# A sparse-attention prelude regrouped: two key slices projected inside the recurrence, and projections, compression and the first head's queries in one block

**Trace summary.** One profiled execution on the slowest core, in us unless ns is written; L12 is line 12 of the kernel. 1 busy time (PEld: TensorE's weight loads), 2 busy tenths in 40 slices (PEclk: granted clock), 3 DMA queues, 4 the chain that ended last, 5 costly groups with the idle time before them and its releaser, 6 DMA issues. The chain is left out here.

```text
span 1990.9 us, 22057 instructions
## 1 busy us (share of the span) xinstructions
PE 1742.8 (88%) x8104; PEld 994.4 (50%) x8104; DVE 763.2 (38%) x1907; ACT 431.6 (22%) x1072; POOL 103.2 (5%) x127
## 2 busy tenths in 40 slices
PE   4999997988998999998977887877889899897886
PEld 2655554445666888747323323333358555632332
DVE  5344445473556654454101111011545454221115
ACT  3323222203445000012201101010122340121122
POOL 1100000000000000000000000000000000011110
PEclk8999997989999999998989989999999999898898
DMA  9533234771111622354999999999611223599995
GB/s 374 192 136 117 96 147 175 266 270 62 40 40 52 231 108 85 144 237 164 383 421 426 427 427 427 427 426 425 246 43 69 86 108 160 205 414 424 424 423 213
DMA packets 68055, 474.79 MB, mean 238 GB/s; under 512 B 11359, under 2 KB 12575, under 8 KB 43249
## 3 DMA queue, kind: packets, MB, share of 16 engines
q1 hardware_dynamic: 51200, 398.66, 49.4%
q0 software_dynamic: 15600, 70.61, 9.3%
q10 hardware_dynamic: 1152, 4.19, 0.5%
HBM read 459.53 MB, written 34.11 MB: 248 GB/s over the span
## 5 line engine op out<-in xcount | busy, mean ns | idle before, releaser
L2105 PE MATMUL moe_ps<-moe_up,moe_hg 128*64 128x512 f32 x1536 | 380.9, 654 | 104.4 <-DMA moe_up<-in_exp_gate 42.8
L2105 PEld LDWEIGHTS moe_ps<-moe_up,moe_hg 128*64 128x64 f32 x1536 | 132.8, 150 | 349.0 <-issue 348.7
L490 PE MATMUL hg_proj<-hT,hg_w 128*128 128x512 f32 x384 | 171.6, 605 | 6.1 <-DMA hg_w<-in_w_hg 6.1
L2142 PE MATMUL moe_ps<-moe_down,moe_midT 128*64 128x512 f32 x720 | 162.7, 601 | 15.6 <-DMA moe_down<-in_exp_down 15.0
L2195 ACT ACTIVATE moe_sig<-moe_ps 128x512 f32<-128x512 f32 (+1 forms) x32 | 15.7, 490 | 545.0 <-PE moe_ps L2105 545.0
L2224 DVE COPY moe_midT<-moe_ps 128x512 f32<-128x512 f32 (+1 forms) x32 | 17.8, 557 | 273.1 <-PE moe_ps L2114 273.1
L490 PEld LDWEIGHTS hg_proj<-hT,hg_w 128*128 128x128 f32 x384 | 73.0, 193 | 94.9 <-issue 87.5
L2234 DVE SCALAR_TENSOR_TENSOR moe_res<-moe_ps,moe_route_slot_share,moe_gain 128x512 f32<-128x512 f32 x64 | 45.1, 746 | 162.3 <-PE moe_ps L2142 162.1
L2142 PEld LDWEIGHTS moe_ps<-moe_down,moe_midT 128*64 128x64 f32 x720 | 54.0, 138 | 103.7 <-issue 102.3
L2180 ACT ACTIVATE moe_hg<-moe_ps,mod,scale_ffn 128x128 f32<-128x128 f32 x248 | 89.9, 467 | 49.1 <-PE moe_ps L2088 49.1
L2216 DVE TENSOR_TENSOR moe_mid<-moe_sig,moe_ps 128x512 f32<-128x512 f32 (+1 forms) x32 | 17.7, 555 | 161.0 <-PE moe_ps L2105 158.2
(11 more groups left out here) (409 smaller groups left out, 2520.8 us busy)
## 6 DMA issues: line engine op xcount, KB each, us to landing
moe_down<-in_exp_down SPq DMA_DIRECT2D x45, 2048.0 KB, 29.0
moe_up<-in_exp_up SPq DMA_DIRECT2D x32, 2048.0 KB, 27.8
moe_up<-in_exp_gate SPq DMA_DIRECT2D x32, 2048.0 KB, 29.2
moe_up<-in_exp_in SPq DMA_DIRECT2D x32, 2048.0 KB, 33.8
rest_w<-in_mod_rest POOLq DMA_DIRECT2D x16, 1536.0 KB, 7.3
hg_w<-in_w_hg SPq DMA_DIRECT2D x32, 512.0 KB, 3.6
rest_w<-in_mod_rest POOLq DMA_DIRECT2D x8, 2048.0 KB, 8.5
xn<-in_w_merge SPq DMA_DIRECT2D x32, 512.0 KB, 4.4
```

The source lines that it names most:

```text
L490: last = pe.matmul(proj[bank][:, :], w[s][:, kc, :], k.hT[:, kc, :], start=(kc == 0), stop=(kc == KC - 1))
L2105: last = pe.matmul(self.up_ps[u][e * SLOTS:(e + 1) * SLOTS, :], self.hg[m % 2][:, kc, e * SLOTS:(e + 1) * SLOTS], w[:, kc, :], start=(kc = ...
L2142: last = pe.matmul(self.res_ps[side][e * SLOTS:(e + 1) * SLOTS, :], self.midT[:, f, e * SLOTS:(e + 1) * SLOTS], w[e][:, f, side * 512:(sid ...
```

**Timings so far.**

- median of 3 runs: 1993.25 us (1984.94 to 2000.85)
- the profiled execution: 1992.76 us, span 1990.9 us
- busy in the span: PE 1742.8 us (88%), DVE 763.2 (38%), ACT 431.6 (22%), POOL 103.2 (5%)
- granted clock, mean: 0.945

**Computes.**

```python
h = _layer_norm(x) * (1 + sc1[:, None]) + sh1[:, None]
proj = h @ w_in[l] + b_in[l]
(hq, hf, hi, hg, nq, kc, vc, ks, vs, kw, vw, ngate, mg_h, mg_n) = jnp.split(proj, split_idx, axis=-1)
o_h = _hgrn2(hq, hf, hi, lb_all[l])                       # reshapes left out
o_h = _rms_norm(o_h) * hg_norm_w * jax.nn.sigmoid(hg)
o_n = _nsa(nq, kc, vc, ks, vs, kw, vw, ngate, ...)
...
def step(S, xs):                                          # in _hgrn2, per chunk of 32 tokens
    q_n, dec_n, u_n = xs
    o_n = jnp.einsum('bhcd,bhde->bhce', q_n, S)
    S = dec_n[..., None] * S + u_n
    return S, o_n
...
def _compress(kv, pos, w1, b1, w2):                       # blocks of 32 tokens, stride 16
    sub = kv.reshape(B, G, ns, CMP_STRIDE, d)
    blocks = jnp.concatenate([sub[:, :, j:ns - r + 1 + j] for j in range(r)], axis=3)
    blocks = (blocks + pos).reshape(B, G, ns - r + 1, CMP_BLOCK * d)
    return jax.nn.silu(blocks @ w1 + b1) @ w2
```

**Change tried.** The recurrence gets the two PSUM banks of its projections from outside. After the last head's state updates, and before its outputs, TensorE projects key slices 0 and 1 into them; SyncE then loads slices 2 and 3. The blocks of projections and of compression become one: it starts with ScalarE evicting slices 0 and 1, and puts the compression's products behind the value projections and two halves of the gate products between its steps. The position sums of the second half go into the buffers of the key slices. The block ends with the first head's query projection. Queries, then compression weights, then the first two bias tables are loaded in it. The attention block starts with the scores and two parts of the second head's query projection.

```diff
-def recurrence(k, gate, squares, first_slices, rest, send_next):
+def recurrence(k, gate, squares, first_slices, rest, key_slices, proj):
...
-        proj = k.banks(ctx, "hg_proj", 2)
...
-                send_next(sp)
+                key_slices.send(sp)
+                for s in range(2):
+                    sp.wait_ge(S["keys_projected"], s + 1)
+                    sp.dma_start(key_slices.w[s], k.i["w_kv"][2 + s]).then_inc(key_slices.loaded[s], 16)
...
                 scores_and_updates(HEADS - 1, False)
+                for s, read in enumerate(("g_kept", "v_kept")):
+                    pe.wait_ge(S[read], HEADS)
+                    pe.wait_ge(key_slices.loaded[s], 16)
+                    for kc in range(KC):
+                        last = pe.matmul(proj[s][:, :], key_slices.w[s][:, kc, :], k.hT[:, kc, :], start=(kc == 0), stop=(kc == KC - 1))
+                    last.then_inc(S["keys_projected"], 1)
                 outputs(HEADS - 1)
...
-def key_values(k, kvT, v_tok, gates, k_cmp, v_cmp, rest, ahead, gate, squares, send_next):
...
+def key_values(k, kvT, v_tok, gates, k_cmp, v_cmp, rest, ahead, gate, squares, queries, q_projected, pair, send_tables):
...
+        parts = k.sb(ctx, "cmp_parts", [P, 2 * P])
+        front = k.sb(ctx, "cmp_front", [P, 2, GROUPS, NS])
+        pre = k.sb(ctx, "cmp_pre", [P, 2, NB])
+        sig = k.sb(ctx, "cmp_sig", [P, 2, NB])
+        ps = pair
         psv = k.banks(ctx, "kv_psv", 2)
         psg, = k.banks(ctx, "kv_psg", 1)
         norm = HeadNorm(k, ctx, gate, squares)
+        cmp_ps, turned_ps = k.banks(ctx, "cmp_ps", 2)
+        out_k, out_v = norm.ps, pair[1]
         wv_loaded = k.sem(ctx, "kv_wv_loaded")
+        first_v = [kvT[:, 2 * s:2 * s + 2, :].rearrange("p g t -> p (g t)").rearrange("p (j l) -> p j l", l=SUB) for s in range(2)]
+        second_v = [w[s].rearrange("p k j -> p (k j)").rearrange("p (j l) -> p j l", l=SUB) for s in range(2)]
...
                 sp.dma_start(ahead.pos[:], k.i["cmp_pos"].rearrange("s d l -> d s l")).then_inc(ahead.pos_loaded, 16)
-                for it in range(1, 4):
-                    for s in range(2):
-                        sp.wait_ge(projected, it * 2 + (s - 1))
-                        sp.dma_start(w[s], w_kv[it * 2 + s]).then_inc(w_loaded[s], 16)
+                for j in range(4, 8):
+                    sp.wait_ge(S["projected"], j - 3)
+                    sp.dma_start(w[j % 2], w_kv[j]).then_inc(w_loaded[j % 2], 16)
+                queries.send(sp)
                 for s in (1, 0):
                     if s == 0:
                         sp.wait_ge(norm.turned, HEADS)
-                    sp.dma_start(ahead.w1[s], w_cmp[s].rearrange("(l d) h -> d l h", d=P)).then_inc(ahead.w1_loaded[s], 16)
-                sp.dma_start(ahead.w2[:], k.i["w_cmp2"].rearrange("s h d -> h s d")).then_inc(ahead.w2_loaded, 16)
+                    sp.dma_start(w1[s], w_cmp[s].rearrange("(l d) h -> d l h", d=P)).then_inc(w1_loaded[s], 16)
+                sp.dma_start(w2[:], k.i["w_cmp2"].rearrange("s h d -> h s d")).then_inc(w2_loaded, 16)
+                send_tables(sp)
...
-                def feature_major(it, s, first):
-                    pe.wait_ge(w_loaded[s], it * 16 + 16)
-                    if not first:
-                        pe.wait_ge(kept, it * 2 + (s - 1))
+                def feature_major(j):
+                    s = j % 2
+                    pe.wait_ge(w_loaded[s], j // 2 * 16 + 16)
+                    pe.wait_ge(S["kept"], j - 1)
                     for kc in range(KC):
                         last = pe.matmul(ps[s][:, :], w[s][:, kc, :], k.hT[:, kc, :], start=(kc == 0), stop=(kc == KC - 1))
-                for s in range(2):
-                    feature_major(0, s, True)
+                def gate_products(chunks):
+                    for c in chunks:
+                        for kc in range(KC):
+                            last = pe.matmul(psg[:, c * 24:(c + 1) * 24], k.hT[:, kc, c * P:(c + 1) * P], wv[:, kc, 4 * P:NV],
+                                             start=(kc == 0), stop=(kc == KC - 1))
+                    return last
                 for j in range(2, 8):
-                    feature_major(j // 2, j % 2, False)
+                    feature_major(j)
                     norm.turn(pe, j - 2)
                 for h in (HEADS - 2, HEADS - 1):
                     norm.turn(pe, h)
                 pe.wait_ge(wv_loaded, 16)
                 for c in range(TC):
                     if c >= 2:
-                        pe.wait_ge(v_kept, c - 1)
+                        pe.wait_ge(S["v_kept"], c - 1)
                     for kc in range(KC):
                         last = pe.matmul(psv[c % 2][:, :], k.hT[:, kc, c * P:(c + 1) * P], wv[:, kc, 0:4 * P],
                                          start=(kc == 0), stop=(kc == KC - 1))
-                    last.then_inc(v_projected, 1)
-                for c in range(TC):
-                    for kc in range(KC):
-                        last = pe.matmul(psg[:, c * 24:(c + 1) * 24], k.hT[:, kc, c * P:(c + 1) * P], wv[:, kc, 4 * P:NV],
-                                         start=(kc == 0), stop=(kc == KC - 1))
-                last.then_inc(g_projected, 1)
+                    last.then_inc(S["v_projected"], 1)
+                for s in range(2):
+                    pe.wait_ge(w1_loaded[s], 16)
+                pe.wait_ge(S["placed"], 4)
+                for half, source in ((0, first_v), (1, second_v)):
+                    for l in range(SUB):
+                        for s in range(2):
+                            last = pe.matmul(cmp_ps[s * 64:(s + 1) * 64, half * P:(half + 1) * P], source[s][:, :, l], w1[s][:, half * SUB + l, :],
+                                             start=(l == 0), stop=(l == SUB - 1), skip_group_check=True)
+                last.then_inc(S["products_done"], 1)
+                gate_products(range(2))
+                pe.wait_ge(S["parts_kept"], 1)
+                for half in range(2):
+                    last = pe.transpose(turned_ps[:, half * P:(half + 1) * P], parts[:, half * P:(half + 1) * P], k.const("ident"))
+                last.then_inc(S["parts_turned"], 1)
+                gate_products(range(2, TC)).then_inc(S["g_projected"], 1)
+                pe.wait_ge(S["act_ready"], 1)
+                pe.wait_ge(w2_loaded, 16)
+                pe.wait_ge(norm.bank_free, HEADS + 1)
+                pe.wait_ge(S["kept"], 8)
+                pe.matmul(out_k[:, 0:NB], w2[:, 0, :], pre[:, 0, :], start=True, stop=True)
+                for g in range(GROUPS):
+                    last = pe.matmul(out_v[0:N_CMP, g * P:(g + 1) * P], pre[:, 1, g * N_CMP:(g + 1) * N_CMP], w2[:, 1, :],
+                                     start=True, stop=True)
+                last.then_inc(S["out_done"], 1)
+                pe.wait_ge(queries.loaded[0], 16)
+                for kc in range(KC):
+                    last = pe.matmul(pair[0][:, :], queries.w[0][:, kc, :], k.hT[:, kc, :], start=(kc == 0), stop=(kc == KC - 1))
+                last.then_inc(q_projected, 1)
...
-                norm.begin_scalar(act)
                 for j, (plane, at) in enumerate(((0, 40), (1, 41), (2, 42), (3, 43), (4, 44), (5, 45), (6, 48), (7, 49))):
-                    act.wait_ge(projected, j + 1)
-                    act.activation(kvT[:, plane, :], ps[j % 2][:, :], ACT.Identity, bias=k.col("b_in", at)).then_inc(kept, 1)
-                    norm.scale(act, j)
-                act.wait_ge(g_kept, 1)
+                    if j >= 2:
+                        act.wait_ge(S["projected"], j - 1)
+                    act.activation(kvT[:, plane, :], ps[j % 2][:, :], ACT.Identity, bias=k.col("b_in", at)).then_inc(S["kept"], 1)
+                    if j == 1:
+                        norm.begin_scalar(act)
+                        norm.scale(act, 0)
+                    if j:
+                        norm.scale(act, j)
+                act.wait_ge(S["products_done"], 1)
...
+                dve.wait_ge(S["kept"], 8)
+                dve.wait_ge(ahead.pos_loaded, 16)
+                for half, out in ((1, second_v), (0, first_v)):
+                    for s in range(2):
+                        pos = ahead.pos[:, s, half * SUB:(half + 1) * SUB].unsqueeze(1).broadcast_to([P, GROUPS * NS, SUB])
+                        dve.tensor_tensor(out[s], first_v[s], pos, ALU.add).then_inc(S["placed"], 1)
+                    dve.drain()
                 for c in range(TC):
                     rest.multiply_second(dve, 3 + HEADS + c)
-                    dve.wait_ge(v_projected, c + 1)
-                    dve.tensor_tensor(v_tok[:, c, :], psv[c % 2][:, :], v_bias[:], ALU.add).then_inc(v_kept, 1)
+                    dve.wait_ge(S["v_projected"], c + 1)
+                    dve.tensor_tensor(v_tok[:, c, :], psv[c % 2][:, :], v_bias[:], ALU.add).then_inc(S["v_kept"], 1)
...
                         turn(h, u)
                         step(scores, h, s, u + 3)
```

(135 more changed lines are left out.)

**After the run.** The kernel now needs 1.0% less time.

The changed kernel took 1971.42 us (median of 4 runs, 1969.46 to 1976.49); the kernel before, run on the same chip, 1996.2 us (4 runs, 1984.94 to 2000.85). The ratio is 0.9897 with a 95% interval of 0.9861 to 0.9933, that is 13 to 28 us of the 1996. The two profiled executions, 1992.76 and 1976.49 us, differ by 16.3.

A forecast was written before the change was run, and what follows sets the result against it. Between the last state updates and first attention scores, TensorE was taken to set the end, with holes. Gains of 14 + 11, and 1 us from the first head's reordered projections, summed to 26 us: predicted 1967 us, range 1957 to 1982.

The forecast's parts named there:

- the likeliest case of the forecast: Whole kernel: faster by over 1%, chance 0.7; within 1% had 0.26 and slower by over 1% had 0.04.
- Two slices in the hole behind the updates: After the last state updates: two slices, 14.06 us, fill TensorE's 10.48 us idle; third slice starts 16 us earlier.
- Longer waits in the value projections: Value projections: evictions follow modulation groups that come by DMA, so waits grow by about 2 us.
- Waits for the norm's bank: Ahead of the values: some 2 us of new waits, because VectorE still multiplies three modulation groups first.
- From the values to the scores: Nearer the scores: placed-keys wait and one block boundary go, gates fill waits, queries run at full clock; 13 us gained.
- the queries at full clock: First head's query projection, before the scores: runs at full clock, one part of the 13 us gain.
- The stages behind: After the stretch: run unchanged and shift; 1 us more from the first head's reordered projections.
- The way to slower: Denser DMA queue delivers 14 groups 9.6 us apart; compression and queries end at 480.8, 6.5 us later, 2000 us in all.
- the forecast of 425 to 433: Last modulation group's multiplication, before at 439.99: put near 425 to 433 us, still ahead of the compression's need.

**Why the prediction was right, and where its sum was off.**

The forecast was faster, 1967 us with a range of 1957 to 1982, from a sum of 26 us; the kernel took 1971.42 against 1996.2, ratio 0.9897 (0.9861 to 0.9933). It is faster, and whether by over 1%, the likeliest case of the forecast, the interval leaves open. The main cause is the removal of TensorE's waits between the recurrence's last state updates and the first attention scores: this stretch fell from 159.6 to 142.7 us, and its waits from 32.1 to 18.9. Both halves of the change carry it. With the two key slices in the recurrence alone the stretch took 149.2 us, with the merged block alone 149.8.

The sum was 9 us too large all the same. That the medians differ by 24.8 us, close to 26, is luck: the four runs before spread from 1984.94 to 2000.85, the profiled pair differs by 16.3, and larger sets of the kernel before had medians of 1991.48 (11 runs) and 1992.99 us (8 runs). Two terms carry most of the error, each by 3.6 us: the loss in the value projections was put too small, and the gain behind them too large.

- **Two slices in the hole behind the updates.** Expected: they fill it, the outputs run at a higher clock, the third slice starts 16 us earlier and the values 14. (The prediction's own figures, 351.4 us before and 334.4 after, give 17.) Measured: 17.1 and 13.1, each from the end of the updates. Right. The chain of 15 VectorE operations on the state took 6.2 us (318.80 to 324.99), and VectorE's work ahead of it makes the rest of the 10.5 us that TensorE was held; two slices of 7.0 us each, which need nothing from it, cover that. The Trainium skill, in "TensorE: Matmul & The Clock Gate", section "Part 1: The HAM clock gate (the "warmup" mystery)", says that the slow clock is the default and that activity lifts it. The trace agrees: the granted clock from the updates' end to the block's end was 0.59 with the hole and 1.00 with the slices in it.
- **Longer waits in the value projections.** A term that was mis-sized: expected a loss of 2 us, measured 5.6 (32.3 to 37.9 us). Of these 3.3 are the longer wait (6.25 us for 2.95) and 2.5 are clock: the two value tiles behind that wait took 16.50 us for 14.00. The prediction had the mechanism: VectorE evicts a value tile only after it has multiplied a modulation group of 1.5 MB, the groups come by DMA, and in the denser block a group landed in 8.4 us for 7.3. It priced the wait too low and the clock behind it at nothing. With the eviction put ahead of the group, and all transfers kept, the wait fell to 1.52 us, the two tiles took 14.00, the stretch 136.1 and the kernel 1965.84 us (ratio 0.9860, 0.9836 to 0.9884). With the groups' loads left out instead, the wait was 0.52. So most of the loss needs both, a late group and an eviction queued behind it. In "Trainium Kernel Development and Optimization", section "Key Constraints", the Trainium skill says that transfers from the queues of SyncE, ScalarE and GpSimd share 16 DMA engines and interleave. The trace agrees: the groups go by GpSimd's queue and the key slices by SyncE's, and with the groups' loads left out the slices landed in 3.4 us for 5.1.
- **Waits for the norm's bank** (the PSUM bank in which the recurrence's output is turned, which VectorE frees between two groups). Expected: 2 us more. Measured: 8.5 for 4.6, so 3.9 more, inside the 13.1 above. Without the groups' loads they were 4.6 again: that much is VectorE's own work, and the lateness of the data the rest.
- **From the values to the scores.** The other mis-sized term: expected a gain of 13 us, measured 9.4 (38.6 to 29.2). The 6.1 us wait for the keys with their positions added went, since these sums now run on VectorE during the values; the gates filled 2.1 us of waits; one block boundary (0.9) went; the compression's products ran at full clock (7.6 us for 9.4). What failed is the queries at full clock: they took 9.10 us, not 7.03, for 8.80 before. I took it that without a boundary in front they would be fast. That is 2.1 of the 3.6 us; the gates and the compression's outputs, each about 0.6 us longer, and the scores' wait, 0.4 longer, are terms that the prediction did not have. With all gates put ahead of the compression the queries took 8.83 us, and the stretch 145.9.
- **The stages behind.** Expected: unchanged, with 1 us from the first head's order. The merge stage began 18.6 us earlier where the scores had begun 17.5 us earlier, which fits; the last expert began 16.2 earlier. No run tested this term by itself.
- **The way to slower**, in which the modulation groups would come 9.6 us apart and the last would end at 468.8 us: its multiplication began at 428.61 us, for 439.99 before. It lay inside the forecast of 425 to 433.

What stays open: what, behind full-clock products and some small steps, would have the queries run at 7.03 us.

**What to carry to other kernels.**

An engine that waits for a serial chain on another engine can take the first work of the next stage, if that work needs only data already there and a free bank; count what the moved work gains and what then waits behind it, and compare two moves part by part before adding them up, because a wait that either of them removes is won only once: here they gave 16.9 us together and 20.2 apart, and the difference lay ahead of the value projections, around one load. Before a stage is made denser, look in each engine's queue for a short instruction that frees a buffer for the critical engine and stands behind one that waits for a transfer: here one swap of two lines took another 6.6 us off the stretch, on top of the 16.9. Price a matmul stage at the clock that the rows of that very place show, not at the best.

**What the runs showed of the hardware that was not expected.**

TensorE can be at the low clock in a stretch in which it waits for nothing. The window of the changed kernel from the compression's products over the gates, transposes and small outputs to the queries (us, PE, PEld, which is TensorE's weight loads, DVE, ACT, POOL, granted clock, DMA share, GB/s):

```profile
427.58:435.21 7.63, 7.63 (x130) 7.51 (x129) 4.78 (x11) 0.00 (x0) 0.00 (x0) 1.00 0.02 5
435.21:440.00 4.79, 4.79 (x46) 4.79 (x44) 0.19 (x2) 1.11 (x4) 0.00 (x0) 1.00 0.00 0
440.20:450.20 10.00, 10.00 (x34) 7.36 (x34) 1.09 (x4) 1.47 (x3) 0.00 (x0) 0.50 0.00 0
450.50:455.47 4.97, 4.97 (x12) 1.90 (x10) 0.00 (x0) 0.00 (x0) 0.00 (x0) 1.00 0.00 0
```

TensorE is shown busy from 411.15 to 455.47 us, the end of the queries. In the compression's products of 128 columns the granted clock is 1.00, and so it is in the first gate products of 24 columns; at about 440 us, still in the gate products, it falls to 0.50, the level of 1.2 GHz, and comes back to 1.00 at about 450, some 4 us into the queries. So a stretch without a wait is not one at full clock, and the queries began slow although nothing had held TensorE for 35 us. Where the low stretch lies shifts between kernels with the same order of work: the second half of the gates and the queries took 5.90 and 9.10 us here, 6.71 and 8.25 with the merged block alone, 5.40 and 9.62 with the values evicted ahead of their modulation groups, so 15.0 us together in these three. With the groups' loads left out they took 6.86 and 9.32, 16.2 together; there the low clock began earlier in the gates. The pair is to be priced as one.

Two limits of this reading: the profile models the ends of matmuls, so "busy" says that no wait is shown, not that the array was full, and weight loads take 4.79 of the 4.79 us of the first gate products. Whether the 24 columns or these loads are what let the clock fall was not tested.
